# First feed-forward stage of a two-layer encoder: x ahead of weight chunks 2 to 4, tile-by-tile start, early low halves on VectorE, small matmuls on zeros first

## The diff under test

SyncE starts the load of chunk 1 once the first two x tiles are in, and those of chunks 2 and 3 once all of x is in. The low halves of chunks 0 to 3 are made by VectorE instead of GpSimd, and the squares and their sums come after all eight high and low x tiles. TensorE takes chunks 0 and 1 in groups of x tiles (`first_two_pe`), and the norm's matmul stands in the middle of chunk 2 instead of behind chunk 1. Before all that TensorE runs 14 fp32 matmuls of 128x128 by 128x128 on zeros into a PSUM bank that is not used then (`warm_pe`). The branch for the later stages (`IN_EARLY`) does what it did.

```diff
--- before.py
+++ after.py
@@ -117,7 +117,7 @@
             _n += 2 if _what == "kq" else V_PARTS[_l][_t][1] // P
 
 
-BY_DVE = set(range(FIRST["in", 1], FIRST["kqv", 1]))
+BY_DVE = set(range(RING)) | set(range(FIRST["in", 1], FIRST["kqv", 1]))
 LO_COUNT, _c = {}, {True: 0, False: 0}
 HI_COUNT = {}
 for _n in range(N_SPLIT):
@@ -354,6 +354,7 @@
         w_in.update({("spare", i): sem(f"w_in_spare{i}") for i in range(SPARE)})
         own_consts_in = sem("own_consts_in")
         eps_set = sem("eps_set")
+        warm_set = sem("warm_set")
         gains_scaled = sem("gains_scaled")
         lam_step = sem("lam_step")
         lam_exp = sem("lam_exp")
@@ -648,6 +649,7 @@
 
         NU_IN = [0, 2, 4]
         IN_EARLY = [(), (0, 2, 1), (0, 2, 1)]
+        WARM, B_WARM = 14, 7
 
         def ffn_buffers(f):
             return (g_full, u_full) if MODE_IN[f] == FULL else (g_win, u_win)
@@ -674,32 +676,29 @@
 
 
             if f == 0:
-                pe.wait_ge(hi_ready, 1)
-                for k in range(DT):
+                first_two_pe(pe)
+            elif IN_EARLY[f]:
+                for k in range(DT - 1):
                     x_wait(pe, nu, k)
-                    block_high(pe, B_G, n0, k, x_of(nu, k), k == 0)
-                weights_wait(pe, n0)
-                for k in range(DT - 1):
-                    block_low(pe, B_G, n0, k, x_of(nu, k), False)
-            for k in range(DT - 1):
-                x_wait(pe, nu, k)
-                for u in IN_EARLY[f]:
-                    if k == 0:
-                        weights_wait(pe, n0 + u)
-                    if k == 0 and f > 0:
-
-                        bank = (B_G, B_U)[u % 2] + u // 2
-                        if f == 2:
-                            pe.wait_ge(side_used, SIDE["gate", 0, 4 + bank] + 1)
-                        elif bank in WO_BANK:
-                            pe.wait_ge(h_new, H0["wo", 0] + WO_BANK.index(bank) + 1)
-                    products(u, k, k + 1)
+                    for u in IN_EARLY[f]:
+                        if k == 0:
+                            weights_wait(pe, n0 + u)
+
+                            bank = (B_G, B_U)[u % 2] + u // 2
+                            if f == 2:
+                                pe.wait_ge(side_used, SIDE["gate", 0, 4 + bank] + 1)
+                            elif bank in WO_BANK:
+                                pe.wait_ge(h_new, H0["wo", 0] + WO_BANK.index(bank) + 1)
+                        products(u, k, k + 1)
             x_wait(pe, nu, DT - 1)
-            for u in range(2 * FT):
-                if f == 0 and u == 0:
-                    mm = block_low(pe, B_G, n0, DT - 1, x_of(nu, DT - 1), True)
-                elif u in IN_EARLY[f]:
+            for u in range(2 if f == 0 else 0, 2 * FT):
+                if u in IN_EARLY[f]:
                     mm = products(u, DT - 1, DT)
+                elif f == 0 and u == 2:
+                    weights_wait(pe, n0 + u)
+                    products(u, 0, DT // 2)
+                    norm_pe(pe, nu)
+                    mm = products(u, DT // 2, DT)
                 else:
                     weights_wait(pe, n0 + u)
                     if u >= 4:
@@ -707,8 +706,41 @@
                         pe.wait_ge(scaled, f * 2 * FT + u - 3)
                     mm = products(u, 0, DT)
                 mm.then_inc(chunk_done, 1)
-                if u == 1:
+                if f > 0 and u == 1:
                     norm_pe(pe, nu)
+
+        def warm_pe(pe):
+
+            pe.wait_ge(warm_set, 1)
+            for _ in range(WARM):
+                pe.matmul(ps[:, B_WARM, 0:P], inv_rms[:, 0:P], inv_rms[:, 0:P], start=True,
+                          stop=True)
+
+        def first_two_pe(pe):
+
+            n0, nu, banks = FIRST["in", 0], 0, (B_G, B_U)
+
+            def high(u, k0, k1):
+                pe.wait_ge(hi_ready, HI_COUNT[n0 + u])
+                for k in range(k0, k1):
+                    x_wait(pe, nu, k)
+                    block_high(pe, banks[u], n0 + u, k, x_of(nu, k), k == 0)
+
+            def lows(u, k0, k1):
+                weights_wait(pe, n0 + u)
+                for k in range(k0, k1):
+                    mm = block_low(pe, banks[u], n0 + u, k, x_of(nu, k), k == DT - 1)
+                return mm
+
+            high(0, 0, 4)
+            lows(0, 0, 4)
+            high(0, 4, 6)
+            high(1, 0, 6)
+            lows(0, 4, 6)
+            lows(1, 0, 6)
+            for u in range(2):
+                high(u, 6, DT)
+                lows(u, 6, DT).then_inc(chunk_done, 1)
 
         def ffn_in_act(act, f):
             n0, nu, mode = FIRST["in", f], NU_IN[f], MODE_IN[f]
@@ -1896,14 +1928,18 @@
                 act.dma_start(h[:, m:m + 2, :], ins["x"][:, m:m + 2, :]).then_inc(x_in[m // 2], 16)
             act.preload_act_table_set("natural_log_exp_and_others")
             act.wait_ge(gains_in, 16)
-            for m in range(DT + 2):
-                if m < DT:
-                    act.wait_ge(x_in[m // 2], 16)
-                    norm_act_high(act, 0, m)
-                if m in (1, 3, 5, 7):
-                    split_hi(act, m // 2)
-                if m >= 2:
-                    norm_act_square(act, 0, m - 2)
+            for m in range(DT):
+                act.wait_ge(x_in[m // 2], 16)
+                norm_act_high(act, 0, m)
+                if m == 0:
+                    split_hi(act, 0)
+                if m == 5:
+                    split_hi(act, 1)
+            for m in range(DT):
+                norm_act_square(act, 0, m)
+                if m == 1:
+                    split_hi(act, 2)
+            split_hi(act, 3)
             act.wait_ge(eps_set, 1)
             act.wait_ge(consts_in, CONSTS)
             ffn_in_act(act, 0)
@@ -1942,8 +1978,12 @@
                 sp.dma_start(raw_of(n)[:, 0:size], ins["w"][n, :, 0:size]
                              ).then_inc(w_in[PLACE[n]], 16)
 
-            for n in range(RING):
-                stream(n)
+            stream(0)
+            sp.wait_ge(x_in[0], 16)
+            stream(1)
+            sp.wait_ge(x_in[DT // 2 - 1], 16)
+            stream(2)
+            stream(3)
             sp.dma_start(consts[:], ins["consts"]).then_inc(consts_in, 16)
             sp.dma_start(gate_bias[:], ins["gate_bias"]).then_inc(consts_in, 16)
             sp.dma_start(head_gains[:, 0:5], ins["head_gains"]).then_inc(consts_in, 16)
@@ -2003,14 +2043,20 @@
         @blk.vector
         def _(dve):
             dve.memset(eps[:], EPS).then_inc(eps_set, 1)
+            dve.memset(inv_rms[:, 0:P], 0.0).then_inc(warm_set, 1)
             dve.wait_ge(gains_in, 16)
             for m in range(DT):
                 dve.wait_ge(x_in[m // 2], 16)
                 norm_dve_low(dve, 0, m)
-                if m % 2 == 1:
-                    norm_dve_add(dve, 0, m // 2)
-            for m in range(DT // 2, DT):
+                if m == 1:
+                    split_lo(dve, 0)
+                if m == 5:
+                    split_lo(dve, 1)
+            for m in range(DT):
                 norm_dve_add(dve, 0, m)
+                if m == 0:
+                    split_lo(dve, 2)
+            split_lo(dve, 3)
             ffn_in_dve(dve, 0)
             ffn_out_dve(dve, 0)
             attention_a_dve(dve)
@@ -2025,6 +2071,7 @@
 
         @blk.tensor
         def _(pe):
+            warm_pe(pe)
             ffn_in_pe(pe, 0)
             ffn_out_pe(pe, 0)
             attention_a_pe(pe)
```

## What the kernel has to compute

```python
D_MODEL, SEQ, DEPTH, D_FF, EPS = 1024, 512, 2, 2816, 1e-6

def rmsnorm(x, gain):
    x32 = x.astype(jnp.float32)
    y = x32 * lax.rsqrt(jnp.mean(x32 * x32, axis=-1, keepdims=True) + EPS)
    return (y * gain.astype(jnp.float32)).astype(x.dtype)

def swiglu(h, w_in, w_out):
    gu = h @ w_in
    g, u = jnp.split(gu, 2, axis=-1)
    return (jax.nn.silu(g) * u) @ w_out

    h = x
    for i in range(DEPTH):
        h = h + 0.5 * swiglu(rmsnorm(h, norm_gains[i, 0]), w_ffn_in[i, 0], w_ffn_out[i, 0])
        ...  # attention, a second swiglu, a gated embedding
```

## Baseline

| | us |
|---|---|
| time, median of 3 runs | 1130.41 (1130.37 to 1233.11) |
| the profiled execution: its own time | 1133.26 |
| the profiled execution: span of the slowest core (core 0) | 1131.5 |
| spans of the eight cores | 1121.0 to 1131.5 |
| TensorE busy, share of the span | 93% |
| share of TensorE in the chain that ended last | 74% |

### Profiler output for the unedited kernel

One profiled execution on the slowest core, in us unless ns is written; L12 is line 12 of the kernel. 1 busy time (PEld: TensorE's weight loads), 2 busy tenths in 40 slices (PEclk: granted clock), 3 DMA queues, 4 the chain that ended last, 5 costly groups with the idle time before them and its releaser, 6 DMA issues.

```text
span 1131.5 us, 15102 instructions; the slowest of 8 cores (1121.0 to 1131.5 us)
## 1 busy us (share of the span) xinstructions
PE 1057.8 (93%) x5705; PEld 875.0 (77%) x5705; DVE 581.4 (51%) x1122; ACT 525.3 (46%) x974; POOL 285.4 (25%) x135
## 2 busy tenths in 40 slices
PE   2999999999999999988999999987999989779998
PEld 1788888888888888666899999986999988675332
DVE  4522222222211124887658996778998666682001
ACT  4422222222232244667557765677766545453101
POOL 2444444443444554223000000000000017550000
PEclk9999999999999999999999999998999989888887
DMA  7323222222233432233339765765775859948995
GB/s 217 94 94 93 93 93 93 94 77 77 76 93 103 135 115 85 85 103 103 117 120 317 259 215 179 234 208 168 253 246 155 254 171 305 324 135 283 338 325 213
DMA packets 58615, 190.64 MB, mean 168 GB/s; under 512 B 6960, under 2 KB 7856, under 8 KB 58544
## 3 DMA queue, kind: packets, MB, share of 16 engines
q1 hardware_dynamic: 56032, 184.41, 51.6%
q10 hardware_dynamic: 2512, 5.28, 1.6%
HBM read 189.40 MB, written 0.26 MB: 168 GB/s over the span
## 4 chain that ended last, share of the span: by engine, by line
PE 74%; DVE 12%; ACT 5%; DMA 4%; issue 3%; POOL 1%; ACTq 0%; DVEq 0%; SPq 0%
PE ps L506 16%; PE ps L514 11%; PE ps L518 11%; PE ps L513 11%; PE ps L1696 8%; PE ps L507 7%; DMA w_raw<-in_w 3%; DVE w_lo L474 2%; PE ps L1086 2%; PE ps L1088 2%; PE ps L1087 2%; DVE q_b L1526 2%; DMA h<-in_x 1%; PE ps L975 1%; POOL w_lo L474 1%
## 5 line engine op out<-in xcount | busy, mean ns | idle before, releaser
L474 POOL TENSOR_TENSOR w_lo<-w_raw,w_hi 128x1024 fp32r<-128x1024 f32 (+2 forms) x124 | 280.4, 2272 | 402.6 <-ACT w_hi L469 402.3
L469 ACT CAST w_hi<-w_raw 128x1024 fp32r<-128x1024 f32 (+2 forms) x286 | 269.5, 957 | 212.1 <-PE ps L518 186.4
L513 PE MATMUL ps<-x_hi,w_hi 128*128 128x512 f32 x416 | 167.9, 404 | 20.1 <-DVE x_lo L599 20.1
L474 DVE TENSOR_TENSOR w_lo<-w_raw,w_hi 128x1024 fp32r<-128x1024 f32 (+2 forms) x162 | 174.6, 1099 | 6.8 <-ACT w_hi L469 6.6
L506 PE MATMUL ps<-xw,w_hi 128*128 128x368 f32 x544 | 166.0, 378 | 5.1 <-DVE w_lo L474 3.7
L514 PE MATMUL ps<-x_lo,w_hi 128*128 128x512 f32 x416 | 167.6, 403 | 0.0
L518 PE MATMUL ps<-x_hi,w_lo 128*128 128x512 f32 x416 | 162.9, 395 | 0.0
L507 PE MATMUL ps<-xw,w_lo 128*128 128x184 f32 x544 | 138.5, 255 | 0.0
L506 PEld LDWEIGHTS ps<-xw,w_hi 128*128 128x128 f32 x544 | 108.4, 199 | 6.2 <-DVE w_lo L474 4.2
L513 PEld LDWEIGHTS ps<-x_hi,w_hi 128*128 128x128 f32 x416 | 78.9, 190 | 43.4 <-ACT w_hi L469 13.8
L507 PEld LDWEIGHTS ps<-xw,w_lo 128*128 128x128 f32 x544 | 110.1, 202 | 0.2
(11 more groups left out here) (217 smaller groups left out, 1656.7 us busy)
## 6 DMA issues: line engine op xcount, KB each, us to landing
w_raw<-in_w SPq DMA_DIRECT2D x261, 512.0 KB, 5.4
w_raw<-in_w SPq DMA_DIRECT2D x48, 384.0 KB, 3.8
w_raw<-in_w SPq DMA_DIRECT2D x48, 320.0 KB, 3.5
w_spare<-in_w SPq DMA_DIRECT2D x21, 512.0 KB, 12.1
bias_a<-in_bias_a ACTq DMA_DIRECT2D x16, 192.0 KB, 4.8
h<-in_x ACTq DMA_DIRECT2D x4, 512.0 KB, 14.5
bias_b<-in_bias_b SPq DMA_DIRECT2D x1, 736.0 KB, 6.7
gate_row<-in_gate_row SPq DMA_DIRECT2D x2, 128.0 KB, 7.0
```

Of the source, the lines that this page charges most:

```text
L469: act.copy(w_buf[i][1][:, 0:size], w_buf[i][0][:, 0:size]).then_inc(hi_ready, 1)
L474: eng.tensor_tensor(w_buf[i][2][:, 0:size], w_buf[i][0][:, 0:size], w_buf[i][1][:, 0:size].bitcast(F32), ALU.subtract).then_inc(done, 1)
L513: pe.matmul(ps[:, bank, :], hi, x[0], start=first, stop=False)
```

## A guess before measuring

TensorE, never idle from 36.97 to 258 us, was taken as the bound, so only the start could gain: 14 us, less about 1 us at chunk 4 and possibly 3 us of slow pace; likeliest 11.5 us, 1119 us, range 1114 to 1124.

## Timing with the edit

Run time went down by 0.69%.

| | before | after |
|---|---|---|
| time, median of 6 runs, us | 1130.39 | 1123.50 |
| lowest of these, us | 1129.32 | 1119.57 |
| ratio after/before, 95% interval | | 0.9931 (0.9903 to 0.9959) |
| the profiled execution, its own time, us | 1133.26 | 1120.59 |
| its span (slowest core), us | 1131.5 | 1118.8 |

The change makes the kernel 0.7% faster, 0.4% to 1.0% by the interval.

What follows compares the result with a forecast made beforehand.

Steps and rivals of the forecast that it cites:

- That everything behind chunk 1 moves with it, and nothing else gains: From 36.97 to 258 us TensorE is never idle, so only an earlier end of chunk 1 can gain.
- x all in near 14 us, the first pair near 7 us: Loads at the start: x with chunks 0 and 1, about 3.1 MB, at an estimated 270 GB/s from 3 us on.
- VectorE's x tiles stretched to 2.9 us by GpSimd beside them, and undisturbed after: Start, VectorE: 0.74 us operations stretched beside GpSimd's low halves; undisturbed, the last low x tile is ready near 17.5 us.
- Chunk 1 ends near 22.5 us, with most of chunks 0 and 1 done at the fast pace when the last low x tile is ready: Start, TensorE: chunk 1 ends near 22.5 us instead of 36.5 us, 14 us gained.
- The zeros may not keep the pace fast, 3 us: Start, TensorE: if the pace is not fast until x arrives, some 15 matmuls cost 0.2 us more each.
- The likeliest case: Whole kernel: a gain of 11.5 us, 1.0%, giving 1119 us.
- About 1 us given back at chunk 4: Chunk 4: its split and the scaling that frees its bank follow the norm; GpSimd needs 7.63 us for three low halves.
- 11.5 us gained, 1119 us: Whole kernel: likeliest gain 1.0%, range 1114 to 1124 us, chance 0.96 of a time within 2%.
- The way to end slower, a fixed order that holds up squares and norm: Start: late chunks 2 and 3 delay squares and norm, eating the gain, and the granted clock falls slightly further: 1133 us.

## Afterwards

### Why the time fell by under one per cent, and what the prediction had right and wrong

**The main cause.** The gain is made in the first 36 us. TensorE starts its first product 3.0 us earlier (10.7 us instead of 13.7), idles 0.8 us instead of 5.8 us until chunks 0 and 1 are through, and does less of that work at the slow pace (3.4 us lost instead of 5.3); chunks 0 and 1 end at 26.4 us instead of 36.2. Behind them TensorE is never idle until past 250 us, so the second product begins 9.9 us earlier on the median core (262.9 us instead of 272.8). At the end of the profiled executions the median core is 10.7 us earlier (1114.0 us against 1124.7), or 9.6 us against the median of the four cores before that kept their clock (1123.6). The measured medians differ by 6.9 us, the ratio being 0.9931 (0.9903 to 0.9959, that is 5 to 11 us, in which the 9.9 us lie).

What made the difference is when the last low part of x is ready: 26.9 us before, 18.7 after. In the old order of TensorE's work 34 of the 48 matmuls of chunks 0 and 1 stand behind it, on every core. With all of the change but TensorE's new order the tile was ready at 18.8 us, chunks 0 and 1 ended at 27.6 us instead of 36.2, and the second product began 8.7 us earlier; the new order adds the other 1.2 us.

**Which part does it.** The earlier start belongs to the order of the loads: with that alone taken back, the first product starts 2.1 us and the second stage 2.3 us later; with that alone added to the old kernel, the first product starts 2.5 us earlier. The idle time belongs to no part alone. Taken back alone, the low halves on VectorE, TensorE's order and the place of the squares cost 0.1, 1.2 and 1.0 us at the second stage and the zeros nothing; with the 2.3 us of the loads the five sum to 4.6 us of 9.9. Added alone to the old kernel, the loads, VectorE's low halves and the squares behind the tiles gain 1.6, 1.9 and -0.2 us. Every kernel built on the new one idles 0.8 to 2.1 us, every one built on the old one 4.2 to 6.1 us.

The last low x tile shows why the parts taken back sum to so little. Without the new loads it is ready 3.8 us later, without VectorE's low halves 1.3 us, without the squares behind the tiles 2.8 us, together 7.9 of the 8.2 us between old and new. The new kernel hardly feels it: in the new order at most 10 matmuls, 2.3 us, must stand behind that tile, and chunks 0 and 1 end 5 to 8 us behind it. So TensorE's new order hides what the other parts do, and they hide what it does. That each part would cost more under the old order is argued from these numbers; no kernel took back the new order together with another part, and none added the new order alone to the old kernel. In the old kernel several causes stand one behind the other (GpSimd's low halves beside VectorE's tiles, weight casts ahead of x tiles on ScalarE, squares that wait for sums). The place of the first two weight casts in ScalarE's order was never changed by itself, so its share is open.

Point by point:

- *That everything behind chunk 1 moves with it, and nothing else gains.* Right to within a microsecond: 9.8 us at chunk 1, 9.9 us at the second product, which in both kernels begins 236.5 us behind the end of chunk 1.
- *x all in near 14 us, the first pair near 7 us.* The last pair landed at 14 us (issued at 3.0 us, 11.1 us to landing). The first was there only at 8.9 us, 1.9 us later than forecast, and the first product followed 1.85 us behind it, once ScalarE had made the first high x tile and the high half of chunk 0.
- *VectorE's x tiles stretched to 2.9 us by GpSimd beside them, and undisturbed after.* Right as a mechanism: all take 0.75 us after. Before, a sum that began 0.56 us behind a GpSimd operation took 2.71 us instead of 0.69 and ended 0.55 us after it. The Trainium skill, page "SBUF — State Buffer", section "SBUF: two separate sides", says that VectorE with two SBUF inputs and GpSimd share a port pair that one of them holds for a whole instruction while the other is blocked; the trace agrees. As a price it was small in the new kernel, where GpSimd's low halves put back alone cost 0.1 us; moving them alone in the old kernel gained 1.9 us.
- *Chunk 1 ends near 22.5 us, with most of chunks 0 and 1 done at the fast pace when the last low x tile is ready.* This is the step that was wrong: it ended at 26.4 us. The tile came about as forecast (17.5 us forecast, 18.7 measured), but by then only 14 to 22 of the 48 matmuls had started. TensorE began at 10.7 us and from then on had more work than time: 11.2 us at the fast pace, 3.4 us for slow pace, 0.8 us idle. With the loads put back to their old order the last tile came 3.8 us later and the idle time stayed at 0.8 us, so the tile no longer sets the end.
- *The zeros may not keep the pace fast, 3 us.* That condition came true, and at its price: on core 2 the granted clock fell to 0.50 (1.2 GHz) by 9 us, with TensorE idle since 6.3 us, and matmuls started 0.43 us apart until about 18 us; on the eight cores the slow pace cost 3.0 to 3.9 us. Without the zeros nothing moved. The Trainium skill, page "TensorE: Matmul & The Clock Gate", section "What's actually happening", says that the throttled clock is the default and that activity releases it, and gives 1.2 GHz when idle; the trace agrees with both levels here. The likeliest case counted only about half of this loss, to go by its sum: 14 us less 1 us is 13, less all of the 3 us would be 10, and 11.5 was forecast, against 9.8 us measured at chunk 1. The trace of the old kernel already showed slow matmuls between gaps.
- *About 1 us given back at chunk 4.* It was not: TensorE is busy without a gap from 29.16 to 250 us, and the way from the end of chunk 1 to the second product takes 236.5 us as before.
- *11.5 us gained, 1119 us.* 9.9 us at the start. The time came out at 1123.5 us, in the range but in its upper end. The interval of the ratio does not say whether more than the start is in the distance. The last stage is one likely part of it, since some cores are granted 0.81 of the clock there in some executions: 281 matmuls in 70 us against 303 at 1.00. Two of the five runs of the new kernel had a pair of cores at a mean clock of 0.963 to 0.969 and took 1125 and 1126 us, the other three 1120 to 1122 us. These two were not profiled; with the old loads put back, the profiled execution had a pair at 0.964 and 0.967, and core 0 of that pair stood at 0.81 from 1035 to 1105 us. Why an execution gets the one or the other is open.
- *The way to end slower, a fixed order that holds up squares and norm.* It did not happen: the norm's matmul starts at 29.2 us behind half of chunk 2 with no wait ahead of it.

### What to carry to other kernels

Where the start of a kernel is a chain of small waits over four engines, take the parts of a change back one at a time and also add them one at a time: here five parts taken back sum to half of the gain and three added sum to a third, since an idle engine can have several causes in a row and several cures side by side. Ask of each wait how much work must stand behind its end: with 34 of 48 matmuls behind the last tile every microsecond of that tile counted, with 10 behind it 3.8 us of it cost no idle time. Account for the start as first work, idle and slow pace: here, once the idle time was gone, an earlier input helped only through the first tile, and matmuls on zeros that ended 4.4 us ahead of the first product paid nothing.

### What the runs showed of the hardware

- In the kernel after (core 2) the granted clock was down to 0.50 (1.2 GHz) by 9 us, after TensorE had been idle from 6.3 us on, and returned to 1.00 (2.4 GHz) at about 18.5 us in products that had begun at 10.7 us with gaps of 0.8 us in all. In the kernel before (core 0) the products began at 13.8 us, with gaps of 6.2 us in all, and still started 0.43 us apart at 28 us; from 31 us on it was 0.23 us.
- In the kernel before the profile's windows give a clock of 1.00 throughout the start, while matmuls started 0.43 us apart, the pace of the 0.50 stretch of the kernel after. The distance between starts was the better witness.
- In the last stage of the kernel before, one die was granted 0.81 (core 0 in every window from 1040 to 1129 us), neither of the levels of the start, and the other die 0.97 to 1.00; in the profiled execution after no core was. With the old loads put back into the kernel after, cores 0 and 1 had it and cores 2 and 3 of the same die had not. A 128x512 matmul of that stage took 0.70 us on core 0 and 0.60 us on core 4 of the kernel before.
- A VectorE operation with two SBUF inputs took 0.69 to 0.75 us alone and up to 2.9 us beside a GpSimd operation of 2.4 us; GpSimd's own took 2.34 to 2.82 us.
